# Modulation units laid in the weight ring as quads at 43 places instead of pairs at 84

**Profile.** One profiled execution on the slowest core, in us unless ns is written; L12 is line 12 of the kernel. 1 busy time (PEld: TensorE's weight loads), 2 busy tenths in 40 slices (PEclk: granted clock), 3 DMA queues, 4 the chain that ended last, 5 costly groups with the idle time before them and its releaser, 6 DMA issues.

```text
span 2476.9 us, 31153 instructions
## 1 busy us (share of the span) xinstructions
PE 2455.2 (99%) x11840; PEld 1921.5 (78%) x11840; DVE 1469.1 (59%) x1934; ACT 1179.1 (48%) x1742; POOL 265.2 (11%) x140
## 2 busy tenths in 40 slices
PE   8999999999999999999999999999999999999999
PEld 7887777777776777788777777888887887878877
DVE  6644444554545554567677676734656476665775
ACT  6644444643544444456555656524525334253363
POOL 0000000000000000002555555101300000000000
PEclk9999999999999999999999999999999999999999
DMA  8578777637787877774333332334435344354434
GB/s 279 172 214 269 258 262 253 219 111 253 242 273 245 269 261 258 229 238 136 98 93 97 93 94 88 115 94 139 144 100 162 123 124 144 118 152 128 128 103 153
DMA packets 278401, 429.39 MB, mean 173 GB/s; under 512 B 14582, under 2 KB 93196, under 8 KB 277644
## 3 DMA queue, kind: packets, MB, share of 16 engines
q1 hardware_dynamic: 277532, 422.54, 54.1%
q10 hardware_dynamic: 752, 5.26, 0.5%
HBM read 425.64 MB, written 2.10 MB: 173 GB/s over the span
## 4 chain that ended last, share of the span: by engine, by line
PE 96%; DVE 1%; ACT 1%; DMA 1%; issue 1%; POOL 0%; SPq 0%; DVEq 0%; ACTq 0%
PE ps L796 67%; PE ps L1187 13%; PE ps L870 3%; PE ps L1170 2%; PE ps L977 1%; PE ps L1298 1%; PE ps L950 1%; PE ps L1316 1%; PE ps L847 1%; PE ps L1142 1%; PE ps L962 1%; DMA ring<-in_att_w_in 1%; PE ps L1307 0%; PE ps L1205 0%; ACT ring_hi L1440 0%
## 5 line engine op out<-in xcount | busy, mean ns | idle before, releaser
L1440 ACT CAST ring_hi<-ring 128x1024 fp32r<-128x1024 f32 (+2 forms) x598 | 620.2, 1039 | 933.4 <-PE ps L796 528.8
L1967 DVE TENSOR_TENSOR ring_lo<-ring,ring_hi 128x1024 fp32r<-128x1024 f32 (+2 forms) x520 | 626.3, 1210 | 639.3 <-ACT ring_hi L1440 636.1
L796 PE MATMUL ps<-ring_hi,act_hi 128*128 128x512 f32 (+2 forms) x1272 | 511.1, 402 | 0.7 <-ACT proj L1519 0.6
L796 PE MATMUL ps<-ring_hi,act_lo 128*128 128x512 f32 (+2 forms) x1272 | 491.7, 387 | 0.0
L796 PE MATMUL ps<-ring_lo,act_hi 128*128 128x512 f32 (+2 forms) x1272 | 490.5, 386 | 0.0
L796 PE MATMUL ps<-ring_hi,features_hi 128*128 128x512 f32 x1152 | 457.8, 397 | 1.1 <-ACT second_block L1757 0.9
L796 PE MATMUL ps<-ring_hi,features_lo 128*128 128x512 f32 x1152 | 449.4, 390 | 0.0
L796 PE MATMUL ps<-ring_lo,features_hi 128*128 128x512 f32 x1152 | 448.5, 389 | 0.0
L796 PEld LDWEIGHTS ps<-ring_hi,act_hi 128*128 128x128 f32 x1272 | 239.5, 188 | 103.9 <-issue 41.4
L796 PEld LDWEIGHTS ps<-ring_hi,act_lo 128*128 128x128 f32 x1272 | 239.2, 188 | 49.8
L796 PEld LDWEIGHTS ps<-ring_lo,act_hi 128*128 128x128 f32 x1272 | 239.9, 189 | 42.4
(11 more groups left out here) (279 smaller groups left out, 2405.0 us busy)
## 6 DMA issues: line engine op xcount, KB each, us to landing
ring<-in_mod_w SPq DMA_DIRECT2D x192, 512.0 KB, 4.8
ring<-in_att_w_in SPq DMA_DIRECT2D x128, 512.0 KB, 3.8
ring<-in_ev_w_in SPq DMA_DIRECT2D x104, 512.0 KB, 4.5
ring<-in_od_w_in SPq DMA_DIRECT2D x96, 512.0 KB, 4.6
ring<-in_lru_w_in SPq DMA_DIRECT2D x64, 512.0 KB, 4.1
ring<-in_ev_w_out SPq DMA_DIRECT2D x40, 512.0 KB, 4.5
ring<-in_lru_w_out SPq DMA_DIRECT2D x40, 512.0 KB, 3.7
ring<-in_od_w_out SPq DMA_DIRECT2D x36, 512.0 KB, 4.8
```

What stands on the lines that cost most here:

```text
L796: mm = pe.matmul(PS[:, bank, 0:n], a, w[:, k - k0, :], start=(k == k_first and j == 0), stop=(k == k_last and j == 2))
L1440: act.copy(high(U, n), raw(U, n)).then_inc(s_hi, 1)
L1967: dve.tensor_tensor(out=low(U, n), in0=raw(U, n), in1=high(U, n).bitcast(F32), op=ALU.subtract).then_inc(s_lo, 1)
```

**Starting point.**

| what | before |
|---|---|
| median time | 2478.13 us |
| the profiled execution, its time | 2478.72 us |
| its span | 2476.9 us |
| TensorE matmul (PE) busy | 2455.2 us, 99% |
| VectorE (DVE) busy | 1469.1 us, 59% |
| ScalarE (ACT) busy | 1179.1 us, 48% |
| PE's share of the chain that ended last | 96% |
| of it, modulation matmuls (L870) | 3% |
| modulation matmuls | 672 instructions, 175.2 to 1030.4 us |
| DMA, mean over the span | 173 GB/s |

**Reference program.**

```python
def modulation(c, mod_w, mod_b):        # layer l of 2, for c and for c_ctx
    return jax.nn.silu(c) @ mod_w[l] + mod_b[l]   # [2048] @ [2048, 6 * 2048]
...
h = rms_norm(x, norm_g) @ w_in          # first block: [256, 2048] @ [2048, n]
...
return x + (y @ w_out)
```

**Change tried.**

`with_mod` takes a list of sizes instead of a number of pairs: at each place it lays that many modulation units in a row. Nearly all places now hold four units (eight k-tiles, twice through the four column groups). 84 places of two become 41 places of four and two of two; the split units keep their order, and the work is the same.

```diff
-def with_mod(units, pairs):
+def with_mod(units, sizes):
     out, n = [], len(units)
-    places = [-(-(j + 1) * n // (pairs + 1)) for j in range(pairs)]
-    if pairs == 2 and n in (3, 4):
-        places = [1, 3]
+    places = [-(-(j + 1) * n // (len(sizes) + 1)) for j in range(len(sizes))]
     for k in range(n + 1):
-        for _ in range(places.count(k)):
-            out += [("mod", next(MOD_UNITS)), ("mod", next(MOD_UNITS))]
+        for place, size in zip(places, sizes):
+            if place == k:
+                out += [("mod", next(MOD_UNITS)) for _ in range(size)]
         out += units[k:k + 1]
     return out
...
-            gaps.append(with_mod(units[at:at + count], p))
+            gaps.append(with_mod(units[at:at + count], [4] * p))
...
-EV_SECOND = with_mod(chunk_units("ev_b", [11]), 4)
+EV_SECOND = with_mod(chunk_units("ev_b", [11]), (4, 4))
-EV_TURNS = lay_turns(0, [(MEM_EV, 0, (3, 4, 4, 3), (1, 2, 1, 1)), (MEM_EV, 1, (3, 4, 4, 3), (1, 2, 1, 1)), (MOBA, 0, (3, 4, 4, 3), (1, 2, 1, 1)),
+EV_TURNS = lay_turns(0, [(MEM_EV, 0, (3, 4, 4, 3), (1, 1, 1, 0)), (MEM_EV, 1, (3, 4, 4, 3), (0, 1, 1, 0)), (MOBA, 0, (3, 4, 4, 3), (1, 1, 1, 0)),
...
-OUT_MID = with_mod(..., 8)
+OUT_MID = with_mod(..., (4, 4, 4, 4))
-OUT_LAST = with_mod([("ev_out", 38), ("ev_out", 39)], 1)
-OD_FIRST = with_mod(chunk_units("od_b", [0])[2:], 2)
-OD_SECOND = with_mod(chunk_units("od_b", [2]), 2)
-OD_THIRD = with_mod(chunk_units("od_b", [8]), 3)
-OD_TURNS = lay_turns(10, [(SWA[j], i, (1, 3, 2, 1), (0, 1, 1, 1)) for j in range(2) for i in range(4)]
-                     + [(DIL, 0, (1, 3, 1, 1), (0, 1, 1, 1)), (DIL, 1, (1, 2, 1, 1), (0, 1, 1, 1)), (DIL, 2, (1, 2, 1, 1), (0, 1, 1, 0)),
-                        (MEM_OD, 0, (1, 1, 1, 1), (1, 1, 1, 1)), (MEM_OD, 1, (1, 2, 1, 0), (0, 0, 0, 0))],
+OUT_LAST = with_mod([("ev_out", 38), ("ev_out", 39)], (2,))
+OD_FIRST = with_mod(chunk_units("od_b", [0])[2:], (4,))
+OD_SECOND = with_mod(chunk_units("od_b", [2]), (4,))
+OD_THIRD = with_mod(chunk_units("od_b", [8]), (2, 4))
+OD_TURNS = lay_turns(10, [(SWA[j], i, (1, 3, 2, 1), (0, 1, 1 - i % 2, 0)) for j in range(2) for i in range(4)]
+                     + [(DIL, 0, (1, 3, 1, 1), (0, 1, 1, 0)), (DIL, 1, (1, 2, 1, 1), (0, 1, 0, 0)), (DIL, 2, (1, 2, 1, 1), (0, 1, 0, 0)),
+                        (MEM_OD, 0, (1, 1, 1, 1), (0, 1, 1, 0)), (MEM_OD, 1, (1, 2, 1, 0), (0, 0, 0, 0))],
```

More of the change, by code:

```diff
@@ L242 @@
 EV_FIRST = chunk_units("ev_b", [6])
-EV_SECOND = with_mod(chunk_units("ev_b", [11]), 4)
-EV_TURNS = lay_turns(0, [(MEM_EV, 0, (3, 4, 4, 3), (1, 2, 1, 1)), (MEM_EV, 1, (3, 4, 4, 3), (1, 2, 1, 1)), (MOBA, 0, (3, 4, 4, 3), (1, 2, 1, 1)),
-                         (MOBA, 1, (3, 4, 3, 3), (1, 2, 1, 1)), (MOBA, 2, (3, 4, 3, 2), (1, 1, 1, 1)), (MOBA, 3, (3, 4, 2, 2), (1, 1, 1, 1))],
+EV_SECOND = with_mod(chunk_units("ev_b", [11]), (4, 4))
+EV_TURNS = lay_turns(0, [(MEM_EV, 0, (3, 4, 4, 3), (1, 1, 1, 0)), (MEM_EV, 1, (3, 4, 4, 3), (0, 1, 1, 0)), (MOBA, 0, (3, 4, 4, 3), (1, 1, 1, 0)),
+                         (MOBA, 1, (3, 4, 3, 3), (0, 1, 1, 0)), (MOBA, 2, (3, 4, 3, 2), (0, 1, 1, 0)), (MOBA, 3, (3, 4, 2, 2), (0, 1, 1, 0))],
                      chunk_units("ev_b", EV_FILL) + chunk_units("uq", range(3), 2))
@@ L250 @@
 OUT_C1 = [("ev_out", 10 + u) for u in range(4, 10)]
-OUT_MID = with_mod(OUT_C1[4:] + [("ev_out", 10 * c + u) for c in range(2) for u in range(4)] + [("ev_out", u) for u in range(20, 32)], 8)
-OUT_LAST = with_mod([("ev_out", 38), ("ev_out", 39)], 1)
-OD_FIRST = with_mod(chunk_units("od_b", [0])[2:], 2)
-OD_SECOND = with_mod(chunk_units("od_b", [2]), 2)
-OD_THIRD = with_mod(chunk_units("od_b", [8]), 3)
-OD_TURNS = lay_turns(10, [(SWA[j], i, (1, 3, 2, 1), (0, 1, 1, 1)) for j in range(2) for i in range(4)]
-                     + [(DIL, 0, (1, 3, 1, 1), (0, 1, 1, 1)), (DIL, 1, (1, 2, 1, 1), (0, 1, 1, 1)), (DIL, 2, (1, 2, 1, 1), (0, 1, 1, 0)),
-                        (MEM_OD, 0, (1, 1, 1, 1), (1, 1, 1, 1)), (MEM_OD, 1, (1, 2, 1, 0), (0, 0, 0, 0))],
+OUT_MID = with_mod(OUT_C1[4:] + [("ev_out", 10 * c + u) for c in range(2) for u in range(4)] + [("ev_out", u) for u in range(20, 32)], (4, 4, 4, 4))
+OUT_LAST = with_mod([("ev_out", 38), ("ev_out", 39)], (2,))
[5 more added lines that the diff above has]
+                        (MEM_OD, 0, (1, 1, 1, 1), (0, 1, 1, 0)), (MEM_OD, 1, (1, 2, 1, 0), (0, 0, 0, 0))],
                      chunk_units("od_b", OD_FILL) + chunk_units("od_c", [0]))
```

**After the run.** The kernel now needs 0.54% more time.

The change made the kernel slower: 2491.69 us median (6 executions, 2488.96 to 2493.31) against 2478.11 us (6 executions, 2477.72 to 2478.27). The ratio is 1.0054, with a 95% interval of 1.0044 to 1.0064, so +13.6 us. The profiled execution has a span of 2490.5 us, against 2476.9 before.

What follows compares the result with a forecast made beforehand. TensorE was taken to bound the stretch from 170 to 1035 us. Removed edges were to save 11 to 13 us, less 1 to 2 us for the ring, giving 2467.5 us from 2478.11, range 2463 to 2475.

Steps and rivals of the forecast that it cites:

- TensorE (PE) bounds the stretch, so PE time saved between 170 and 1035 us comes off the end: Modulation stretch: TensorE is busy almost without a break, the chain that ended last is 96% PE, so savings shorten the kernel.
- A quad of modulation units takes 2.04 us; 41 edges (the time lost going into such a group of matmuls and out of it) at 0.32 us save 13 us, of which 11 to 13 come through: Around modulation matmuls: a quad takes 2.04 us against 2.35 for two pairs; attention matmuls beside some pairs limit the saving.
- Where two split units stand between quads, the next load is just in time; I take 1 to 2 us for the ring: Six turns of the odd layer: the split unit behind the second quad loads just in time, costing 1 to 2 us.
- The other side: Behind nearly every quad: bursts outrun the DMA, 41 waits of 0.5 us, 21 us against 13, ending at 2486 us; slower: 0.06.

**Why the prediction was wrong.**

The forecast was 2467.5 us (2463 to 2475); the kernel took 2491.69, and before 2478.11.

**Main cause.** Two costs, about 25 us together, met a saving of about 12 us. The larger, 13.8 us, is late loads: the quads' loads come in bursts that the eight-place ring can't even out, above all where two quads stand two split units apart in the odd layer. Buffers come free one by one while TensorE works through five to seven split units, with the DMA under half busy (0.45 of its time in one such stretch); then eight come free within about 10 us, the DMA runs full (363 to 391 GB/s), and the next split unit lands too late for its high and low parts to be made. With the modulation loads cut to a quarter and nothing else changed, the quads took 2477.9 us, 13.8 us less; with full loads and the same quads spread three to five split units apart in the odd layer, 2478.1 us, 13.6 us less. Either brings the kernel back to the time before, and no further, because waits that bytes don't make eat the saving: with quarter loads 9.6 us of waits for low parts and 1.7 us of lower clock were left (the spread also moved one of these waits out, 2.94 us). The pairs took 2477.8 us with quarter loads, so in them the bytes cost nothing.

**"TensorE (PE) bounds the stretch, so PE time saved between 170 and 1035 us comes off the end": right about PE's work, wrong about the end.** It held for the kernel before, where PE was idle for 3.4 us between 170 and 1060 us. But the change was also one in the order of the loads, and it ended the state from which the argument was read: the share of DMA in the chain that ended last went from 1% to 3%, PE's from 96% to 92%.

**"A quad of modulation units takes 2.04 us; 41 edges (the time lost going into such a group of matmuls and out of it) at 0.32 us save 13 us, of which 11 to 13 come through": right.** The quad took 2.04 us. With quarter loads and the splits laid seven places ahead, quads took 2472.8 us against 2477.8 for pairs with quarter loads: 5.0 us came through, beside some 7 us of small new waits (for the modulation sums, the evictions and the attention's copies). By these two traces the edges gave 0.29 us each, 11.7 us for 41. The Trainium skill's page "TensorEngine Tiling (Array Packing)", section "Tiling Modes", Key Properties, says that changing the tiling mode drains TensorE. The trace fits this with a cost of about 0.3 us for going into the column groups and out again; that a drain makes it, no run shows.

**"Where two split units stand between quads, the next load is just in time; I take 1 to 2 us for the ring": this is the step that failed.** The whole loss against the edges was 18.3 us of waits for the split units' low parts (`ring_lo`), 1.5 us for a landing and 5.1 us of lower clock, 24.9 us. The ring's share of it, what went when the modulation units loaded a quarter of their bytes, was 8.7 + 1.5 + 3.4 = 13.6 us by the traces (13.8 us by the times). The other 11.3 us is the order of the splits, for which the forecast had no term. It named the main spots, quads with two split units between them (four of these five waited, 7.4 us), and the right limit, but it took a load's landing (5.1 us) and the mean rate (2.15 us a unit) from a kernel whose loads were evenly spread. Around two close quads, from 905 to 925 us, modulation and split units landed 7.1 to 7.2 us after their issue, and the mean rate hid a DMA that alternates between under half busy and full. The other side was priced too, as 0.5 us behind nearly every quad, 2486 us; in fact 12 waits of 0.3 to 2.9 us and the lower clock made the loss, only part of it by the DMA, so that its sum came near the measured time is in part luck. A slower kernel had got 6 chances in 100.

**What it did not see: ScalarE and VectorE look ahead in places, not in split units (11.3 us).** The five ring places by which the program lets their splits run ahead of TensorE hold only one split unit, by the order of the ring, behind 81 split units with quads, against 6 with pairs. So behind a quad the next casts stand behind evictions in ScalarE's program, and the parts come late whatever was loaded: 1.14 us three times, 2.94 us, and 2.93 us at 682 us (where VectorE's subtractions stood behind a reciprocal that waited 7.2 us for ScalarE), all unchanged by the quarter loads. Allowing seven places removes these waits (2472.8 against 2477.9 us with quarter loads). With full loads it costs 12.8 us more (2504.5 us): a cast that waits for a late load then holds up the evictions behind it on the same engine (13.7 us of TensorE's waits, against 0.7 with five places), and about 6 us more go to the lower clock behind the longer waits.

**Nor the clock.** Behind three waits of 2.3 to 2.9 us, the matmuls ran for 3 to 4 us at steps of 0.43 us instead of 0.23, the level of 1.2 GHz instead of 2.4 (granted clock 0.52 to 0.57 in these windows), and lost 5.1 us. A wait of 2.4 us at 924 us was followed by no such stretch, nor was the wait of 2.94 us with quarter loads; what decides it is open. The Trainium skill's page "TensorE: Matmul & The Clock Gate", section "Wait — 56ns, not 53.3ns?", gives 426.7 ns from start to start at 512 columns at the low level and 215.7 at the high; the trace agrees at the low one and shows about 227 at the high one.

**What to carry to other kernels.**

In a ring that is refilled as its places come free, the order of the units is also the schedule of the DMA: units that the engine uses up quickly must be spread out, or the loads come in bursts while the mean rate still looks easy. Before grouping such units, work out the tightest stretch of ring places, not the mean: how much engine time lies between a buffer's release and its next use, against all loads that were released with it. Here the two kernels had nearly the same mean rate (244 and 240 GB/s). And a look-ahead counted in places means something else as soon as the mixture in those places changes.

**What the runs showed that was not expected.**

A longer look-ahead made the kernel slower by 12.8 us with full loads and faster by 5.1 us with quarter loads: an engine whose program puts a cast before an eviction turns a late load into a late eviction. The DMA reached 391 GB/s in a window of 4 us, against a mean of 240 over the stretch. And a few short waits of TensorE cost more than their own length: behind three of them, 8.2 us in all, 5.1 us went to the lower clock.
